# Stick-breaking attention block: one of the four prefix products of a step moved from VectorE to GpSimd

## The edit

The product of slot 7 with slot 6, `("e", k, 3)`, is issued by GpSimd in place of VectorE, with the same operands at the same place of `PLAN`. It waits, as before, for the product that makes slot 6. It signals a semaphore of its own, `s_e7`, for which the last part of `val` waits; `s_e` now counts three products in a step.

```diff
@@ -607,6 +607,7 @@
         s_e = sem("s_e")
+        s_e7 = sem("s_e7")
         s_end = sem("s_end")
@@ -885,6 +886,11 @@
                     e0.tensor_tensor(out=ROOT[h], in0=TMP[:, 0:2], in1=HALF[:, 0:2],
                                      op=ALU.pow).then_inc(s_root, 1)
+                elif kind == "e" and item[2] == 3:
+                    k = item[1]
+                    f = F[k % 3]
+                    e.wait_ge(s_e, 3 * k + 2)
+                    e0.tensor_tensor(out=f[:, 7, :], in0=f[:, 7, :], in1=f[:, 6, :], op=ALU.mult).then_inc(s_e7, 1)
                 elif kind == "tot":
@@ -1199,13 +1205,13 @@
                     elif part == 1:
                         e.wait_ge(s_fv, 4 * (8 - s))
-                        e.wait_ge(s_e, 4 * k + 2)
+                        e.wait_ge(s_e, 3 * k + 2)
                         tiles = [(2, 1), (4, 3), (6, 5)]
                     elif part == 2:
-                        e.wait_ge(s_e, 4 * k + 3)
+                        e.wait_ge(s_e, 3 * k + 3)
                         tiles = [(1, 0), (3, 2), (5, 4)]
                     else:
-                        e.wait_ge(s_e, 4 * k + 4)
+                        e.wait_ge(s_e7, k + 1)
                         tiles = [(7, 6)]
@@ -1632,7 +1638,7 @@
-                elif kind == "e":
+                elif kind == "e" and item[2] < 3:
                     _, k, part = item
@@ -1641,15 +1647,12 @@
                     elif part == 1:
-                        e.wait_ge(s_e, 4 * k + 1)
+                        e.wait_ge(s_e, 3 * k + 1)
                         e0.tensor_tensor(out=f[:, 6, :], in0=f[:, 6, :], in1=f[:, 4, :], op=ALU.mult).then_inc(s_e, 1)
                     elif part == 2:
-                        e.wait_ge(s_e, 4 * k + 1)
+                        e.wait_ge(s_e, 3 * k + 1)
                         e0.tensor_tensor(out=f[:, 1:6:2, :], in0=f[:, 1:6:2, :], in1=f[:, 0:5:2, :],
                                          op=ALU.mult).then_inc(s_e, 1)
-                    else:
-                        e.wait_ge(s_e, 4 * k + 2)
-                        e0.tensor_tensor(out=f[:, 7, :], in0=f[:, 7, :], in1=f[:, 6, :], op=ALU.mult).then_inc(s_e, 1)
```

## The program it belongs to

```python
def stick_breaking_attention(q, k, v):
    # A[t,s] = sigmoid(z_ts) * prod_{s<j<t} (1 - sigmoid(z_tj)), strictly causal
    ...
        z = jnp.einsum('bqhd,bkhd->bhqk', qb, kb, preferred_element_type=jnp.float32) * scale
        log_fail = jnp.where(mask, jax.nn.log_sigmoid(-z), 0.0)
        after = lax.cumsum(log_fail, axis=3, reverse=True) - log_fail
        log_a = jax.nn.log_sigmoid(z) + after
        a = jnp.where(mask, jnp.exp(log_a), 0.0)
        outs.append(jnp.einsum('bhqk,bkhd->bqhd', a.astype(v.dtype), vb))

# layer: h = x; proj = rms_norm(h) @ w_in; y_pool = pool_mixer(u); y_sb = rms_norm(attention) * g_sb
#        h += rms_norm(concat[y_pool, y_sb] @ w_out)          D_MODEL 1024, SEQ 8192, BATCH 2
#        h += rms_norm(sqrelu(rms_norm(h) @ w_up) @ w_down)    D_FF 4096
#        h += sigmoid(h @ w_gate) * rms_norm(p @ w_ple)
```

## Baseline

| | before |
|---|---|
| median of 3 runs | 1778.63 us (1775.03 to 1929.93) |
| profiled execution: its time / span of its slowest core | 1780.79 us / 1779.3 us |
| spans of the eight cores | 1764.9 to 1779.3 us |
| PE, DVE, ACT, POOL busy over the span | 87%, 67%, 57%, 20% |
| chain that ended last, by engine | PE 60%, DVE 10%, ACT 9%, issue 9%, POOL 4%, DMA 4% |
| granted TensorE clock, mean of the slowest core | 0.955 |

### Profiler output for the unedited kernel

One profiled execution on the slowest core, in us unless ns is written; L12 is line 12 of the kernel. 1 busy time (PEld: TensorE's weight loads), 2 busy tenths in 40 slices (PEclk: granted clock), 3 DMA queues, 4 the chain that ended last, 5 costly groups with the idle time before them and its releaser, 6 DMA issues.

```text
span 1779.3 us, 40516 instructions; the slowest of 8 cores (1764.9 to 1779.3 us)
## 1 busy us (share of the span) xinstructions
PE 1549.5 (87%) x14344; PEld 843.7 (47%) x14344; DVE 1185.0 (67%) x1949; ACT 1019.0 (57%) x1447; POOL 355.9 (20%) x526
## 2 busy tenths in 40 slices
PE   2798889998899898988869878799999999999996
PEld 0443444443343343434324334466666666666663
DVE  1357888889999989999978868434434443443443
ACT  1366677877878877878768868233333233323331
POOL 2111222331332323333231221210100000010000
PEclk9899999999999989999989989699999999999998
DMA  9773423455253325232364344452222222222220
GB/s 204 204 150 76 94 58 75 99 85 87 74 81 68 86 38 87 45 56 39 70 99 103 76 129 146 115 147 68 79 70 76 98 80 70 68 80 69 80 73 36
DMA packets 94467, 157.40 MB, mean 88 GB/s; under 512 B 22528, under 2 KB 64064, under 8 KB 92224
## 3 DMA queue, kind: packets, MB, share of 16 engines
q1 hardware_dynamic: 72624, 109.71, 20.1%
q0 software_dynamic: 21648, 45.10, 16.9%
HBM read 187.26 MB, written 29.39 MB: 122 GB/s over the span
## 4 chain that ended last, share of the span: by engine, by line
PE 60%; DVE 10%; ACT 9%; issue 9%; POOL 4%; DMA 4%; SPq 3%; DVEq 0%; ACTq 0%; POOLq 0%
PE BG L1247 10%; PE Z L1261 10%; PE PX L1220 6%; PE Z L1155 6%; PE BG L1006 5%; PE BG L1019 4%; ACT FT L1436 4%; PE PX L1285 3%; PE PX L976 3%; DVE MS L1633 2%; DVE XT L1669 2%; PE PX L1179 2%; ACT FT L1470 2%; DMA yscr<-XT 2%; PE PX L1185 2%
## 5 line engine op out<-in xcount | busy, mean ns | idle before, releaser
L1436 ACT ACTIVATE FT<-Z 128x1024 f16<-128x1024 f32 x576 | 569.3, 1028 | 148.6 <-PE PX L1220 81.1
L1491 ACT ACTIVATE MS<-BG 128x512 f32<-128x512 f32 x128 | 76.4, 597 | 337.0 <-PE BG L1247 336.8
L1220 PE MATMUL PX<-FT,BIG 128*64 128x256 f16 x2304 | 245.2, 297 | 17.5 <-DVE FT L1648 7.1
L1247 PEld LDWEIGHTS BG<-MS,BIG 128*128 128x128 bf16 x4096 | 241.9, 98 | 31.2 <-issue 1.5
L1247 PE MATMUL BG<-MS,BIG 128*128 128x128 bf16 x4096 | 252.0, 220 | 1.1 <-DVE MS L1573 1.1
L891 POOL COPY MS<-MS 128x4 f16<-128x4 f16 x112 | 128.2, 1145 | 569.1 <-DVE MS L1633 569.0
L1155 PE MATMUL Z<-MS,BIG 64*128 64x256 bf16 x2304 | 214.5, 282 | 25.3 <-ACT FT L1436 24.5
L1633 DVE TENSOR_TENSOR_SCAN MS<-PX,MS 128x520 f16<-128x520 f16 x144 | 177.8, 1234 | 66.4 <-PE PX L1179 64.4
L1706 DVE TENSOR_TENSOR FT<-MS 128x512 bf16<-128x512 f32 x64 | 44.3, 692 | 217.8 <-ACT MS L1491 217.8
L1220 PEld LDWEIGHTS PX<-FT,BIG 128*64 128x64 f16 x2304 | 111.9, 112 | 150.1 <-issue 129.2
L1155 PEld LDWEIGHTS Z<-MS,BIG 64*128 64x128 bf16 x2304 | 77.4, 95 | 159.1 <-issue 151.3
(11 more groups left out here) (161 smaller groups left out, 2207.1 us busy)
## 6 DMA issues: line engine op xcount, KB each, us to landing
BIG<-xkp SPq DMA_DIRECT2D x64, 512.0 KB, 4.6
FT<-g_post SPq DMA_DIRECT2D x47, 512.0 KB, 3.9
XT<-xtp POOLq DMA_DIRECT2D x20, 512.0 KB, 7.7
wuscr<-w_up POOLq DMA_DIRECT2D x32, 256.0 KB, 4.9
wdscr<-w_down POOLq DMA_DIRECT2D x32, 256.0 KB, 4.1
BIG<-wuscr SPq DMA_DIRECT2D x2, 4096.0 KB, 17.1
BIG<-wdscr SPq DMA_DIRECT2D x2, 4096.0 KB, 19.4
BIG<-w_in SPq DMA_DIRECT2D x24, 256.0 KB, 11.6
```

Source lines behind the costliest of these rows:

```text
L1220: inst = e0.matmul(OB[lo:hi, :], lhsT=FVP[pr][:, at + lo:at + hi], rhs=F[k % 3][:, slot, hh * 256:(hh + 1) * 256], start=(t == 0 and part ...
L1247: inst = e0.matmul(BG[r % 2][:, i * 128:(i + 1) * 128], lhsT=WUP[:, kc, (4 * q + i) * 128:(4 * q + i + 1) * 128], rhs=hnT[b % 2][:, kc, :] ...
L1436: e0.activation(out=F[k % 3][:, 1 + 2 * a:3 + 2 * a, :].rearrange("p j (h t) -> p j h t", h=2), in_=Z[n % 2][:, :].rearrange("p (h j t) -> ...
```

## A guess before measuring

VectorE was taken to bound 500 to 900 us, sharing the limit with TensorE from 100 to 500. Gain 6 to 20 us, less 0 to 15 (TensorE) and 0 to 10 (copy): about 1776 us, no change; range 1750 to 1835.

## Timing with the edit

Slower: a run takes 1.3% more time than it did.

| | before | the change |
|---|---|---|
| median of the runs | 1777.34 us | 1799.92 us |
| range of four runs each | 1775.03 to 1929.93 us | 1797.23 to 1801.21 us |
| ratio to before, 95% interval | | 1.013 (1.0114 to 1.0147) |
| span of the profiled slowest core | 1779.3 us (core 0) | 1795.7 us (core 4) |
| DVE / POOL busy over the span | 1185.0 / 355.9 us | 1173.6 / 530.2 us |

The ratio leaves out the run of 1929.93 us, in which the chip was in a slower state; a fourth run of the kernel before took 1776.05 us.

A forecast was written before the change was run, and what follows sets the result against it.

The forecast's parts named there:

- Who comes first: Before the scan, VectorE is already in its 1536-element product; GpSimd's product waits 0.9 us, then runs beside the scan.
- What VectorE's time is worth: Removing VectorE's 0.41 us product nets 0.1 to 0.3 us in some 65 steps that VectorE bounds: 6 to 20 us.
- The length of GpSimd's product: GpSimd's product of slot 7 with slot 6 was taken, as a guess, to last 1.3 us.
- Holding the next local product: GpSimd's product outlasts the scan by 0.1 to 0.3 us, and the next step's first local product waits for it.
- TensorE's wait for the last value product: Outside the VectorE-bound stretch, TensorE's last value product waits until the scan's end, giving back 0 to 15 us.
- The copy to D1 behind the product: The copy queues behind GpSimd's product and can be held through a whole step, costing 0 to 10 us more.
- The path to slower that the prediction named: Product of 2 us or held past the scan: TensorE and VectorE wait some 0.5 us more in 130 steps, 1840 us.

## Looking back

### Why the prediction had the size in its range and the direction wrong

The forecast was 1776 us, no change, with a small gain of VectorE's left over; the kernel took 1799.92 us, slower by 1.3% (1.1% to 1.5%).

**The main cause** is that in the last step of 30 of the 32 sequences GpSimd's product gets ahead of VectorE's 1536-element product and holds it for 0.85 us (1.80 us, not 0.95), 26 us in all on core 4. With GpSimd's product started after that one in those 32 steps alone, the time fell from 1799.9 to 1783.6 us, from 1.0130 to 1.0031 of the time before. In the kernel in which GpSimd writes its result where TensorE doesn't need it, the same one wait took it from 1795.9 to 1772.2 us, 22 us by their ratios.

The Trainium skill says on the page SBUF — State Buffer, under "Who interferes with whom", that a VectorE instruction with two SBUF inputs contends with a GpSimd instruction that reads SBUF, and that of the two the later one blocks until the first is done. The trace agrees in both orders: VectorE first, GpSimd's product takes 1.73 us instead of 1.14; GpSimd first, VectorE's takes 1.80 instead of 0.95.

**Who comes first was the step that failed.** The prediction had VectorE in the 1536-element product when GpSimd arrives, so that GpSimd waits 0.9 us and then runs beside the scan, which holds nobody. That was read from one ordinary step, and in none of the 112 ordinary steps was the long product held (in 84 of them GpSimd came while it ran, in 28 later, on core 4). In the last step of a sequence a further product of VectorE's (32 partitions, 0.42 us) stands between the product that releases GpSimd and the 1536-element one. GpSimd comes during it, is let in at its end, and VectorE's long product is second. All 30 held products had that short one ahead of them.

**A part of the price is paid on TensorE.** It needs the held product's result: its waits for that product on core 4 grew from 7.2 to 23.1 us. In the held step at 704 us it stood for 1.44 us, and then its granted clock was at 0.50, 1.2 GHz, for 10 us, with six matmuls at 0.85 us and not 0.52. The granted clock of the attention, as a mean of the cores, was 0.948 before, 0.937 in the change, and, with TensorE not waiting for GpSimd, 0.941 with the held products and 0.947 without. The prediction had no term for this. How much of the 22 us goes through the clock, no run separates.

**What VectorE's time is worth** was overrated. The prediction counted the removed 0.41 us in full in the 65 steps that VectorE bounds, and after what GpSimd's product takes back left 6 to 20 us. With the product left out and nothing in its place the kernel took 1765.9 us, 13 us less than before over all 144 steps, for 59 us of work. In part VectorE stood instead before its scan, waiting for TensorE's transposes 62 times and 80.6 us, not 47 times and 65.9 us. With GpSimd's product beside it, never ahead of the long one, and TensorE not waiting for it, 0.3% was left of the gain, 5 us. With TensorE waiting for it, as it must, the kernel was 0.3% slower than before: the change would have gained nothing even without the held products.

**The length of GpSimd's product** was guessed at 1.3 us; it is 1.14 us with nothing in its way. The Trainium skill gives, on the page GPSIMD Engine Reference, section "Elementwise — side-by-side cycle accounting", about 2.6 cycles an element for `tensor_tensor` (measured for an fp32 add), and 1.2 GHz in an example; the estimate from that, 512 x 2.6 / 1.2 GHz = 1.11 us, agrees with the shortest fp16 one in the trace, 1139 ns.

**Holding the next local product.** The prediction had GpSimd's product outlast the scan by 0.1 to 0.3 us in every step, and so hold the next local product. In the 74 ordinary steps in which it came during the long product and waited for most of it, it ended before the scan did, by 0.35 us in the median. Only 9 local products were held on core 4, by 0.3 to 1.6 us each (7.5 us together), where GpSimd came to its product late, behind root products or DMA issues of its own queue.

**TensorE's wait for the last value product** was put at 0 to 15 us. That range held: taking the wait away made 6 us of difference with the held products there, no more than the intervals allow for, and 11 us without them. That it is so small fits GpSimd's product ending before the scan does. VectorE's own product, put behind the scan so that it ended 0.3 us after it, made the kernel 24 us slower, with TensorE waiting for it 80 times on core 4; I had expected almost nothing of that.

**The copy to D1 behind the product** was given 0 to 10 us and cost nothing that shows: on core 4 the scan waited 0.5 us for it in all.

**The sum** of the prediction gives 1778 us and not 1776 with the middle of each term (13 us won, 7.5 and 5 given back); the difference changes nothing.

The path to slower that the prediction named (a product of 2 us or one held past the scan, holding VectorE and TensorE in some 130 steps, 1840 us) isn't what happened. The holding came in a quarter of that many steps, and it hung on a 0.42 us product in VectorE's order, not on how long GpSimd takes. That the time still fell within 1750 to 1835 us is owed to a range wide enough for a cost that was not in the sum.

The steps add up so, in ratios to before: without the product 0.9927; with GpSimd's beside it, never ahead of the 1536-element product, and TensorE not waiting, 0.9971; with that product held in 30 steps 1.0096; with TensorE's wait too, 1.0130.

### What to carry to other kernels

Before work moves to GpSimd beside a VectorE that multiplies pairs from SBUF, look in every kind of step, the rare ones too, at which instruction VectorE will be in when GpSimd is released: in the steps here whoever was second waited until the other's instruction was nearly done, and GpSimd's, at 1.14 us, was the longer. Let GpSimd wait for VectorE's last such product ahead of one that does not contend (here the scan), not for its operands alone: in 32 of 144 steps that was worth 1.0% of the time, though it did not turn the loss into a gain. And first leave the work out for one run: that tells what its absence is worth, here 13 us for 59 us of busy time.

### What was not expected of the hardware

GpSimd is not always let in at the end of a VectorE product. In the change its product that came at 703.88 us, during the 0.42 us product, got in right after that one. But a copy of four columns that came at 719.82 us, in the midst of back-to-back products, took 3.93 us; at its shortest it takes 0.19 us. That is far longer than the one instruction of VectorE's that the rule of the Trainium skill (SBUF — State Buffer, "Who interferes with whom") would have it wait for; here the measurement decides.

The traces before and with the change, counted over all eight cores, narrow it. In most places VectorE's next product starts, by the record, some 0.08 us before the last one's end. There a waiting copy got in 877 times and was passed over 2065 times. Where the next product started at the last one's end or later (by 0 to 3.7 us), the copy got in 93 times of 93. The 0.42 us product is of this second kind: it ended at 703.76 + 0.42 = 704.18 us, and the 1536-element one started at 704.22 us. Yet GpSimd's large product also got in each of the 14 times that it waited at an end of the first kind. Whether the held steps hang on that gap or only on VectorE's short product being there, no run tells apart.
